# Seven block products for eight in the up projections, with weight sums on GpSimd, input sums on VectorE and squared hidden tiles through DRAM

**Trace summary.** How to read it: one execution, slowest core, us unless ns; L and a number is a source line. 1 busy time by engine, 2 the same in 40 slices (tenths; PEclk the granted TensorE clock), 3 DMA queues, 4 the chain that set the end, 5 groups by cost and what they waited for, 6 DMA issues and landing times.

```text
span 2729.7 us, 34859 instructions
## 1 busy us (share of the span) xinstructions
PE 2647.9 (97%) x14016; PEld 2223.5 (81%) x14016; DVE 1219.2 (45%) x1366; ACT 777.5 (28%) x1173; POOL 149.3 (5%) x152
## 2 busy tenths in 40 slices
PE   6999999999999999999999997999999999999999
PEld 4999998778888888888899886666688888888887
DVE  5436434447444444443533543777254333333332
ACT  5436222113211122112211333777233112211120
POOL 0000000000000000000000002666000000000000
PEclk9999999999999999999989997999999999999999
DMA  6331422221323332321222353554211111111111
GB/s 271 101 109 39 163 92 82 88 81 51 101 93 102 99 93 92 105 79 53 107 68 82 108 166 104 129 128 111 110 39 55 47 54 47 46 46 46 54 47 70
DMA packets 77026, 242.69 MB, mean 89 GB/s; under 512 B 7936, under 2 KB 24320, under 8 KB 73728
## 3 DMA queue, kind: packets, MB, share of 16 engines
q1 hardware_dynamic: 76928, 241.29, 27.8%
HBM read 211.90 MB, written 29.36 MB: 88 GB/s over the span
## 4 chain that ended last, share of the span: by engine, by line
PE 90%; DVE 5%; ACT 2%; DMA 1%; issue 1%; POOL 1%; SPq 0%; ACTq 0%; DVEq 0%; POOLq 0%
PE PS L1506 22%; PE PS L1508 22%; PE PS L1507 22%; PE PS L1608 5%; PE PS L1609 5%; PE PS L1610 5%; DVE KEEP L1427 2%; PE PS L1850 1%; PE PS L1863 1%; PE PS L1831 1%; ACT PS L911 1%; PE PS L1787 1%; PE PS L1832 1%; POOL A L605 1%; DVE H_LO L1030 1%
## 5 line engine op out<-in xcount | busy, mean ns | idle before, releaser
L1506 PE MATMUL PS<-H_HI,W_HI 128*128 128x512 f32 x1280 | 501.8, 392 | 3.1 <-DVE H_LO L1030 3.1
L1508 PE MATMUL PS<-H_HI,W_LO 128*128 128x512 f32 x1280 | 498.4, 389 | 0.0
L1507 PE MATMUL PS<-H_LO,W_HI 128*128 128x512 f32 x1280 | 498.1, 389 | 0.0
L1192 DVE SCALAR_TENSOR_TENSOR X<-PS,MODV,X 128x1024 f32<-128x1024 f32 x148 | 189.9, 1283 | 471.3 <-PE PS L1508 471.3
L1506 PE MATMUL PS<-HID_HI,W_HI 128*128 128x512 f32 x1024 | 398.9, 390 | 0.0
L1508 PE MATMUL PS<-HID_HI,W_LO 128*128 128x512 f32 x1024 | 398.4, 389 | 0.0
L1507 PE MATMUL PS<-HID_LO,W_HI 128*128 128x512 f32 x1024 | 398.4, 389 | 0.0
L356 ACT ACTIVATE W_HI<-RAW 128x1024 fp32r<-128x1024 f32 x208 | 216.4, 1052 | 620.0 <-PE PS L1508 551.4
L1608 PE MATMUL PS<-W_HI,H_HI 128*128 128x256 f32 x1216 | 349.1, 287 | 5.9 <-DVE H_LO L1030 5.7
L1610 PE MATMUL PS<-W_LO,H_HI 128*128 128x256 f32 x1216 | 347.0, 285 | 0.0
L1609 PE MATMUL PS<-W_HI,H_LO 128*128 128x256 f32 x1216 | 347.0, 285 | 0.0
(11 more groups left out here) (144 smaller groups left out, 2988.0 us busy)
## 6 DMA issues: line engine op xcount, KB each, us to landing
RAW<-in_wt SPq DMA_DIRECT2D x208, 512.0 KB, 3.5
MODRAW<-in_modw SPq DMA_DIRECT2D x96, 512.0 KB, 4.5
QK<-qk_scratch SPq DMA_DIRECT2D x16, 768.0 KB, 6.3
MOD<-in_modw SPq DMA_DIRECT2D x8, 1024.0 KB, 18.2
qk_scratch<-KOUTA SPq DMA_DIRECT2D x16, 512.0 KB, 5.8
qk_scratch<-KOUTB SPq DMA_DIRECT2D x16, 512.0 KB, 3.8
QK<-qk_scratch SPq DMA_DIRECT2D x16, 512.0 KB, 8.1
X<-in_xT SPq DMA_DIRECT2D x4, 1024.0 KB, 8.0
```

The source lines that it names most:

```text
L1192: dve.scalar_tensor_tensor(X[:, k, :], flat(acc(u % 2)), MODV[:, gate + k:gate + k + 1], X[:, k, :], ALU.mult, ALU.add).then_inc(sem["acc_ ...
L1506: pe.matmul(dst, w_hi, m_hi, start=first, stop=False)
L1507: pe.matmul(dst, w_hi, m_lo, start=False, stop=False)
L1508: return pe.matmul(dst, w_lo, m_hi, start=False, stop=last)
```

**Starting point.**

| what | before |
|---|---|
| time, median of 3 | 2728.9 us (2726.65 to 2729.16) |
| profiled execution, its own time | 2731.49 us |
| its span | 2729.7 us |
| TensorE (PE) busy | 2647.9 us, 97% |
| PE weight loads (PEld) | 2223.5 us, 81% |
| VectorE (DVE) | 1219.2 us, 45% |
| ScalarE (ACT) | 777.5 us, 28% |
| GpSimd (POOL) | 149.3 us, 5% |
| share of PE in the chain that ended last | 90% |
| mean granted TensorE clock | 0.988 |

**Reference program.**

```python
h = _modulate(_rmsnorm(x, norm_g[layer, 1]), sh2, sc2)
y = jnp.square(jax.nn.relu(h @ mlp_w_up[layer])) @ mlp_w_down[layer]
x = x + g2[:, None, :] * y
```

**Change tried.** Of the 32 up tiles of an MLP the first four stay as they were. The other 28 are taken as 14 pairs. A pair is a 2 x 2 block matrix of weights (two halves of the input features by two tiles) against a 2 x 2 block matrix of inputs (two halves of the features by two token halves). It is made by the Winograd form of Strassen's scheme: seven block products, each 4 input blocks by 3 matmuls of 512 columns, in place of eight. GpSimd makes four sums of weight blocks for each pair, VectorE makes four sums of input blocks once for each MLP and adds the products together (seven additions of 128x512 for each pair), and ScalarE does relu and square.

The hidden tiles go to DRAM in float32. All up tiles come first, then all down tiles, with the hidden tiles read back four at a time and cut then. x is written to DRAM at the start of the MLP, its place in SBUF holds the weights of every other pair, and it is read back before the down tiles.

```diff
+UPS = FF // P
+PAIRS = UPS // 2 - 2
+PRODUCTS = 7
+BLOCKS = 6
+A1, S2, S1, S3, S4, A22 = range(BLOCKS)
...
+        BLOCK_AT = {A1: (0, 0), S2: (1, 0), S1: (1, 1), S3: (2, 0), S4: (2, 1), A22: (3, 0)}
...
+        def sum_block(x, b):
+            s, kh = BLOCK_AT[b]
+            return S_RAW[x][:, 4 * kh:4 * kh + 4, s * P:(s + 1) * P]
...
+        HS = [SCR[:, 0:4, half_of(1)], TN[:, 0:4, half_of(1)]]
+        PRODUCT_BANK = [0, 1, 2, 3, 4, 5, 2]
+        MLPS = ((1, 1, T_M0, U_M0), (4, 3, T_M1, U_M1))
...
+            def mlp(m, mods):
+                r, s, t0, u0 = MLPS[m]
+                sp.wait_ge(sem["acc_free"], freed(u0 - 1))
+                sp.dma_start(XD[:], X[:]).then_inc(sem["x_spilled"], 16)
+                load_raw(sp, Count(t0 + 5))
+                for i in range(4):
...
+                def load_pair(p):
+                    sp.wait_ge(sem["w_lo"], blocks_cut(m, p, A22).v)
+                    for f in range(2):
+                        sp.dma_start(RAW[:, f, :], wt[(p * 2 + t0 + 6 + f).v]).then_inc(sem[f"raw_in{f}"], 16)
+
+                def pair(p, x):
+                    store(p, 0, 0, 0, 0)
+                    if mods:
+                        load_mod(sp, p // 2 * 3 + 49 + 2 * x)
+                    load_pair(p + 1)
+                    if mods and x == 0:
+                        load_mod(sp, p // 2 * 3 + 50)
+                    store(p, 2, 0, 1, 1)
+                    store(p, 3, 1, 2, 0)
+                    store(p, None, 1, 3, 1)
+
+                load_pair(Count(0))
+                with sp.Fori(0, PAIRS // 2 - 1) as i:
+                    for x in range(2):
+                        pair(Count(x, 2, i), x)
+                pair(Count(PAIRS - 2), 0)
+                p = Count(PAIRS - 1)
...
+                sp.wait_ge(sem["product"], count_of(m, p, PRODUCTS, 1).v)
+                for b in range(2):
+                    sp.wait_ge(sem[f"pl_out{b}"], 64 * (m + 1))
+                sp.dma_start(HRAWX[:], HIDD[0:4].rearrange("j p s -> p j s")).then_inc(sem["hr_in0"], 16)
+                store(p, 0, 0, 0, 0)
+                load_raw(sp, Count(t0 + UPS + 2))
+                sp.wait_ge(sem["hr_in0"], 64 * m + 16)
+                sp.dma_start(X[:, 0:4, :], XD[:, 0:4, :]).then_inc(sem["xm_lo"], 16)
+                load_raw(sp, Count(t0 + UPS + 3))
...
+                sp.wait_ge(sem["product"], count_of(m, p, PRODUCTS, 6).v)
+                for b in range(2):
+                    sp.wait_ge(sem[f"hs_out{b}"], 64 * (PAIRS // 2) * m + 64)
+                load_hid(Count(1), 1)
+                store(p, 2, 0, 1, 1)
+                sp.wait_ge(sem["hid_lo"], UPS * m + 4)
+                sp.dma_start(X[:, 4:8, :], XD[:, 4:8, :]).then_inc(sem["xm_hi"], 16)
...
+                def weight_sums(p, x):
+                    done = count_of(m, p, 4, 0)
+                    to = {b: sum_block(x, b) for b in (S1, S2, S3, S4)}
+                    for f in range(2):
+                        pool.wait_ge(sem[f"raw_in{f}"], ((p * 2 + t0 + 4) // 2 * 16).v)
+                    pool.tensor_tensor(to[S1], raw_block(1, 0), raw_block(1, 1), ALU.add).then_inc(sem["w_sum"], 1)
+                    pool.tensor_tensor(to[S3], raw_block(0, 0), raw_block(1, 0), ALU.subtract).then_inc(sem["w_sum"], 1)
+                    pool.wait_ge(sem["w_sum"], (done + 1).v)
+                    pool.tensor_tensor(to[S2], to[S1], raw_block(0, 0), ALU.subtract).then_inc(sem["w_sum"], 1)
+                    pool.wait_ge(sem["w_sum"], (done + 3).v)
+                    pool.tensor_tensor(to[S4], raw_block(0, 1), to[S2], ALU.subtract).then_inc(sem["w_sum"], 1)
+
+                pool.wait_ge(sem["x_spilled"], 16 + 32 * m)
+                pool.wait_ge(sem["t_done"], 16 * r + 16)
+                weight_sums(Count(0), 0)
+
+                def next_sums(p, x):
+                    pool.wait_ge(sem["product"], count_of(m, p, PRODUCTS, 1).v)
...
+                def block_cut(p, x, b):
+                    if b in (A1, A22):
+                        f = int(b == A22)
+                        act.wait_ge(sem[f"raw_in{f}"], ((p * 2 + t0 + 4) // 2 * 16).v)
+                        src = raw_block(1, 1) if f else RAW[:, 0, :].rearrange("p (k c) -> p k c", k=8)
+                    else:
+                        act.wait_ge(sem["w_sum"], count_of(m, p, 4, {S1: 1, S3: 2, S2: 3, S4: 4}[b]).v)
+                        src = sum_block(x, b)
+                    act.activation(block_of(x, b)[0], src, ACT.Copy).then_inc(sem["w_hi"], 1)
+
+                def keep(p, x):
+                    act.wait_ge(sem["product"], count_of(m, p, PRODUCTS, 1).v)
+                    act.activation(HS[x][:, 0, :], PS[:, PRODUCT_BANK[0], :], ACT.Copy).then_inc(sem["s_kept"], 1)
...
+                def finish(p, x, n, c):
+                    h = HS[x][:, c, :]
+                    act.wait_ge(sem["c_made"], count_of(m, p, PRODUCTS, n).v)
+                    act.activation(h, h, ACT.Relu).then_inc(sem["relu_made"], 1)
+                    act.wait_ge(sem["relu_made"], (count_of(m, p, 4, RELU_AT[n]) + 4 * (m + 1)).v)
+                    act.activation(h, h, ACT.Square).then_inc(sem["h_made"], 1)
...
+                    keep(p, x)
...
+                    for b in range(BLOCKS):
+                        block_cut(p + 1, 1 - x, b)
+                    finish(p, x, 2, 0)
+                    finish(p, x, 5, 3)
+                    finish(p, x, 6, 1)
+                    finish(p, x, 7, 2)
...
+                def plain(i):
+                    h = plain_out(i)
+                    act.wait_ge(sem["acc_full"], u0 + i + 1)
+                    act.wait_ge(sem["acc_free"], freed(u0 + i - 1))
+                    act.activation(h, acc((u0 + i) % 2), ACT.Relu).then_inc(sem["relu_made"], 1)
+                    act.wait_ge(sem["relu_made"], count_of(m, Count(0), 4, 0).v + 4 * m + i + 1)
+                    act.activation(h, h, ACT.Square).then_inc(sem["acc_free"], 1)
...
+                for i in range(8, 16):
+                    k = i - 8
+                    hi_piece(r, i)
+                    sh = NORMS[r][0] + k
+                    act.activation(t_raw(3 if k < 4 else 2)[:, k % 4, :], TN[:, k, half_of(1)], ACT.Identity,
+                                   bias=MODV[:, sh:sh + 1]).then_inc(sem["r_made"], 1)
...
+                def t_sum(t, a, b, op, known):
+                    dve.wait_ge(sem["t_sum"], 6 * m + known)
+                    dve.tensor_tensor(t_raw(t), a, b, op).then_inc(sem["t_sum"], 1)
+
+                def t_cut(t, n):
+                    hi, lo = t_block(t)
+                    dve.wait_ge(sem["t_hi"], 4 * m + n)
+                    dve.tensor_tensor(lo, t_raw(t), hi.bitcast(F32), ALU.subtract).then_inc(sem["t_lo"], 1)
...
+                def block_cut(p, x, b):
+                    hi, lo = block_of(x, b)
+                    dve.wait_ge(sem["w_hi"], blocks_cut(m, p, b).v)
+                    if b in (S1, S2):
+                        dve.wait_ge(sem["w_sum"], count_of(m, p, 4, 3 if b == S1 else 4).v)
+                    src = (RAW[:, 0, :].rearrange("p (k c) -> p k c", k=8) if b == A1 else
+                           raw_block(1, 1) if b == A22 else sum_block(x, b))
+                    dve.tensor_tensor(lo, src, hi.bitcast(F32), ALU.subtract).then_inc(sem["w_lo"], 1)
+
+                def combine(p, x, n, after, bank, a, c):
+                    dve.wait_ge(sem["product"], count_of(m, p, PRODUCTS, after).v)
+                    if n == 1:
+                        dve.wait_ge(sem["s_kept"], count_of(m, p, 1, 1).v)
+                    else:
+                        dve.wait_ge(sem["c_made"], count_of(m, p, PRODUCTS, n - 1).v)
+                    dve.tensor_tensor(HS[x][:, c, :], PS[:, bank, :], HS[x][:, a, :], ALU.add).then_inc(sem["c_made"], 1)
+
...
+                def c11(p, x):
+                    combine(p, x, 1, 3, PRODUCT_BANK[2], 0, 1)
+                    combine(p, x, 2, 3, PRODUCT_BANK[1], 0, 0)
+
+                def c22(p, x):
+                    combine(p, x, 3, 5, PRODUCT_BANK[4], 1, 2)
+                    combine(p, x, 4, 5, PRODUCT_BANK[3], 1, 1)
+                    combine(p, x, 5, 5, PRODUCT_BANK[3], 2, 3)
+
+                def c12(p, x):
+                    combine(p, x, 6, 6, PRODUCT_BANK[5], 1, 1)
+
+                def c21(p, x):
+                    combine(p, x, 7, 7, PRODUCT_BANK[6], 2, 2)
...
+                    block_cut(p + 1, 1 - x, A1)
+                    c11(p, x)
+                    if mods:
+                        mod_reduce(dve, p // 2 * 3 + 48 + 2 * x)
+                    block_cut(p + 1, 1 - x, S2)
+                    block_cut(p + 1, 1 - x, S1)
+                    block_cut(p + 1, 1 - x, S3)
+                    c22(p, x)
+                    if mods and x == 0:
+                        mod_reduce(dve, p // 2 * 3 + 49)
+                    block_cut(p + 1, 1 - x, S4)
+                    block_cut(p + 1, 1 - x, A22)
+                    c12(p, x)
+                    c21(p, x)
...
```

(186 more changed lines are left out.)

247 lines of the change are left out of this document (198 added, 49 removed).

**Effect.** The edit saved 1.5% of the run time.

The changed kernel takes 2686.89 us (median of 4, 2685.54 to 2689.06) against 2728.95 us before: ratio 0.9849, 95% interval 0.9831 to 0.9866. It is 42 us faster, 1.5%, which is clear of the noise. The prediction had 2666 us with a range of 2652 to 2694 us. The profiled execution took 2685.54 us, its span is 2683.8 us.

A forecast was written before the change was run, and what follows sets the result against it. TensorE was taken to bound both MLPs: 2728.9 us less 76.3 us for 336 matmuls dropped, plus 12 us for seams, summed to 2665 us. The prediction was 2666 us, with a range of 2652 to 2694 us.

The forecast's parts named there:

- The gross gain: Up-tile pairs of both MLPs: 84 matmuls a pair instead of 96, 336 fewer, 76.3 us off TensorE's path.
- a pair's other work fits beside 84 matmuls: Steady pairs: loads, GpSimd's sums and VectorE's work fit beside 19.1 us of matmuls, about 4 us to spare.
- the size of the seams: Stage changes in the MLPs: 4 to 5 us of waiting each, 1 to 2 us at the turn; 12 us added.
- the turn to the down tiles: Hidden tiles and x come back, 9.5 us per 2 MB, mostly under the last pair; 1 to 2 us of waiting.
- the entry: Behind the first four up tiles: VectorE's passes and ScalarE's emptying cost 4 to 5 us of waiting for each MLP.
- VectorE's ten passes: Behind the first four up tiles: ten passes of 2048 elements, about 24 us, in a stretch of some 44 us.
- The way to end slower that was named: GpSimd and VectorE slow each other, or loads land late: 3.5 us more a pair, 98 us, 2751 us; slower 0.07.

**Why the prediction was right in direction, and which term was mis-sized.**

**The gross gain was right.** The prediction said that TensorE bounds both MLPs and that 336 matmuls of 0.227 us, 76.3 us, leave its path. That is why the kernel is faster at all. With the eighth product put back the kernel took 2749.1 us, 62.2 us more than with seven; the other 14 us are seams that got shorter, by the matmuls missing in windows of 20 us (94 missing with eight products, 157 with seven). Between the seams every window is full with either.

**That a pair's other work fits beside 84 matmuls was right, but by less than the 4 us it was given.** GpSimd's four sums of weight blocks were put at 1.04 us each, from another operation of the same shape; they took 1.32 to 1.67 us in the mean, and 1.28 us even with VectorE idle. Why the row taken for them was cheaper was not tested. With two modulation rows in each of ten pairs, in place of three for every two pairs, a pair of the first MLP took 20.7 us instead of 19.0 us, and waits of 11.2 us came up. The changed kernel alternates two rows and one, and there TensorE does not wait between the seams.

**The step that failed is the size of the seams,** the places where one stage passes into the next: "4 to 5 us of waiting for each MLP, and 1 to 2 us at the turn", 12 us in all. They cost about 34 us, and that is the main cause of 42 us gained where 76 left TensorE. Three things were missed.

- At the turn to the down tiles 49 matmuls are missing in the first MLP and 32 in the second, 18 us against 2 to 4 predicted. The prediction asked whether x and the hidden tiles come back in time. What mattered was the order of VectorE's work: a weight tile that landed after 14.5 us (median 3.6 us) stood ahead of the additions to x for which TensorE waited. With the additions and the hidden tiles' cuts ahead of that weight cut the kernel became 11.8 us faster (2682.7 to 2670.9 us, with the entry in order and the modulation rows moved in both) with the DMA engines as full as in the changed kernel (340 against 341 GB/s). With the additions moved ahead but a hidden tile's cut put last, the time stayed (2686.0 us): in the first MLP the waits moved to that cut and to a modulation row, and only the turn of the second MLP got shorter, by 15 matmuls.
- At the second pair of the first MLP TensorE waited 4.1 us, which was in no term. VectorE waited 2.86 us there for a modulation row whose load is issued behind a store, ahead of the cuts and additions that TensorE needed.
- Behind the five longest waits (2.7 to 4.1 us) 8 to 13 matmuls ran at 0.43 us each, not 0.227 us: some 9.5 us, which was in no term. Waits at the seams sum to 21.5 us; the few microseconds left are restarts behind each wait.

**At the entry the size was close and the cause was half right.** Where the pairs begin behind the four plain up tiles, 23 matmuls (5.2 us) are missing in the first MLP and 27 (6.1 us) in the second, against 4 to 5 us. The prediction named VectorE's ten passes, which took 24.9 us in the second MLP against 24, and ScalarE's emptying of the last plain accumulator ahead of the third product. TensorE did wait 3.3 us for one in both MLPs, but for the third of the four, ahead of the first product. But emptying it early changed nothing (2686.2 us): TensorE met VectorE's chain a little later, from the input sums through the cut that frees the weight slot, the next load, GpSimd's sums and the additions. Cutting the first pair's blocks ahead of the input sums' low cuts, with one sum moved into VectorE's idle time, gave 10.7 us (2676.2 us). The 4 to 5 us had no sum behind them, so that they came close is in part luck.

**The way to end slower that was named did not come.** GpSimd and VectorE did slow each other, but in the steady pairs TensorE hid it. Its price of 2751 us also left out the 12 us of seams that the forecast counts; with them it is 2763 us. What stays open: the second pair's wait in the first MLP was removed only together with the move of the modulation rows that overfilled later pairs, so its worth was not measured by itself. By the traces, the stretch from the last plain matmul to the third pair fell from 44.4 to 38.7 us with that move.

**What to carry to other kernels.**

When work is taken off the engine that bounds, price the stages' seams as carefully as the steady state: at each one, list what every in-order engine does ahead of the item that the bounding engine waits for, and ask when that item's own inputs land. The engine that ends a wait need not be the one that sets it; taking away one wait and finding it again further on, with the time unchanged, is how the true chain shows. A load that is issued behind a store, or a cut of a tile wanted later that stands ahead of an addition wanted now, cost nothing here in the middle, as long as there was slack, and microseconds at a turn.

**What the runs showed of the hardware.**

The half clock did not follow every wait of the same length, and it did not always cost time. With the additions moved first at the turn, the entry of the second MLP had the same 3.3 us of waiting, and the window behind it shows a granted clock of 1.00 where the changed kernel's shows 0.84; TensorE then waited 2.5 us for VectorE instead, and the time was the same: from the last plain matmul to the third pair it was 44.8 us, against 44.6 us.

VectorE's input sums of 2048 elements slowed beside GpSimd. At the entry of the second MLP the chain has three of the same shape one by one (start, length), and GpSimd's timeline has its last sum there:

```profile
2038.90 3.31 DVE T_RAW L1531
...
2042.24 3.28 DVE T_RAW L1531
...
2045.54 2.31 DVE T_RAW L1531
```

```profile
2040.13 3.23 POOL L746 TENSOR_TENSOR S_RAW<-RAW,S_RAW 128x512 f32<-128x512 f32 x1
```

GpSimd's sum ends at 2043.4 us and took 3.23 us, where one took 1.28 us with VectorE idle. The Trainium skill ("SBUF — State Buffer", Who interferes with whom) says that a VectorE instruction with two inputs in SBUF contends with a GpSimd instruction that reads SBUF; the 1 us on the first sum agrees, and so do the 2 us on GpSimd's. The second sum overlapped GpSimd's for 1.1 us only, by recorded spans that are rough on GpSimd, and was as slow; so no price for each microsecond of overlap follows from this.
